# Merge weights issued ahead of two waits of the load queue in a one-core decoder step

**Profiler page.** One profiled execution on the slowest core, in us unless ns is written; L12 is line 12 of the kernel. 1 busy time (PEld: TensorE's weight loads), 2 busy tenths in 40 slices (PEclk: granted clock), 3 DMA queues, 4 the chain that ended last, 5 costly groups with the idle time before them and its releaser, 6 DMA issues.

```text
span 1819.8 us, 26366 instructions
## 1 busy us (share of the span) xinstructions
PE 1688.6 (93%) x8980; PEld 1117.9 (61%) x8980; DVE 579.6 (32%) x1495; ACT 458.6 (25%) x1040; POOL 297.6 (16%) x488
## 2 busy tenths in 40 slices
PE   5999789999999999879997889999999999999996
PEld 2854458577858778768886655454444444445465
DVE  1213750487047834200116721111111111111136
ACT  1313651455144433200002211111111111111124
POOL 0000110022001110000000522222222222222231
PEclk8999999999999999989998889999999999999998
DMA  9213451200211088474110459999999999999481
GB/s 400 82 47 109 178 189 47 93 31 23 94 53 43 4 331 347 162 287 170 58 70 24 163 206 407 415 409 400 399 402 406 407 396 388 391 383 381 193 368 61
DMA packets 57197, 410.31 MB, mean 225 GB/s; under 512 B 12955, under 2 KB 18716, under 8 KB 29986
## 3 DMA queue, kind: packets, MB, share of 16 engines
q1 hardware_dynamic: 36210, 365.65, 50.7%
q0 software_dynamic: 19184, 42.58, 6.1%
q10 hardware_dynamic: 1728, 1.05, 0.2%
HBM read 391.79 MB, written 42.07 MB: 238 GB/s over the span
## 4 chain that ended last, share of the span: by engine, by line
PE 68%; DMA 12%; DVE 10%; ACT 6%; issue 2%; POOL 2%; SPq 0%; PEld 0%; ACTq 0%; DVEq 0%; POOLq 0%; PEldq 0%
PE ps L957 12%; PE ps L1120 11%; PE ps L916 10%; DMA arena<-wexp 9%; PE ps L894 6%; PE ps L1125 5%; PE ps L1144 5%; PE ps L1151 3%; PE ps L997 3%; PE ps L865 2%; DVE arena L1627 2%; ACT arena L625 2%; ACT arena L627 2%; PE ps L1106 2%; DVE arena L1612 2%
## 5 line engine op out<-in xcount | busy, mean ns | idle before, releaser
L1120 PE MATMUL ps<-arena 128*128 128x512 f32 x592 | 264.0, 599 | 11.8 <-DMA arena<-wexp 10.2
L1120 PEld LDWEIGHTS ps<-arena 128*128 128x128 f32 x592 | 110.4, 192 | 152.1 <-issue 152.1
L916 PE MATMUL ps<-Hb,arena 128*128 128x260 f32 x768 | 174.1, 391 | 0.0
L916 PEld LDWEIGHTS ps<-Hb,arena 128*128 128x128 f32 x768 | 149.2, 195 | 24.5 <-ACT arena L1263 0.7
L2073 DVE TENSOR_TENSOR arena<-ps,arena 128x256 f32<-128x256 f32 x73 | 26.2, 359 | 417.7 <-ACT arena L1376 417.7
L1485 POOL DMA_INDIRECT yrows<-arena x72 | 74.3, 1031 | 426.8 <-issue 426.8
L957 PE MATMUL ps<-Hb,arena 128*128 128x260 f32 x512 | 125.3, 401 | 14.5 <-DMA arena<-wq 14.0
L1125 PE MATMUL ps<-arena 128*64 128x256 f32 x1152 | 132.3, 382 | 0.8 <-issue 0.7
L1144 PE MATMUL ps<-arena 128*128 128x512 f32 x288 | 129.6, 592 | 0.0
L2082 DVE COPY arena<-ps 128x512 f32<-128x512 f32 x108 | 74.7, 692 | 152.1 <-PE ps L1144 105.8
L957 PEld LDWEIGHTS ps<-Hb,arena 128*128 128x128 f32 x512 | 101.7, 200 | 32.9 <-DMA arena<-wq 14.6
(11 more groups left out here) (341 smaller groups left out, 2211.9 us busy)
## 6 DMA issues: line engine op xcount, KB each, us to landing
arena<-wexp SPq DMA_DIRECT2D x73, 2048.0 KB, 16.8
arena<-wq SPq DMA_DIRECT2D x44, 2048.0 KB, 8.2
arena<-wexp SPq DMA_DIRECT2D x72, 1024.0 KB, 19.6
arena<-yrows SPq DMA_DIRECT2D x4, 4096.0 KB, 22.1
arena<-st_in SPq DMA_DIRECT2D x8, 1024.0 KB, 10.1
Xb<-vs POOLq DMA_DIRECT2D x16, 512.0 KB, 9.7
st_out<-arena SPq DMA_DIRECT2D x8, 1024.0 KB, 9.6
Xb<-xT SPq DMA_DIRECT2D x2, 2080.0 KB, 17.9
```

Source lines behind the costliest of these rows:

```text
L916: mm = pe.matmul(ps[:, bank, 0:HALF], ring[:, q % 4, a, c, :], H[:, c, halves[b][0]:halves[b][1]], start=(c == 0), stop=(c == KC - 1))
L1120: mm = pe.matmul(ps[:, 0, :], xe[:, 0, c, :], GU[k % 4][:, c, :], start=(c == 0), stop=(c == KC - 1))
```

**Old kernel.**

| | before |
|---|---|
| device time, median of 3 | 1820.7 us (1820.6 to 1821.24) |
| span of the profiled execution | 1819.8 us |
| PE busy | 1688.6 us (93%) |
| DVE / ACT / POOL busy | 579.6 / 458.6 / 297.6 us |
| merge products (L957) on the chain that ended last | 12% of the span |

**Task.**

```python
def _token_mixer(h, s_gla, s_hgrn, ...):
    z = jnp.einsum('bld,de->ble', h, w_in)
    qa, ka, va, ga, gk_lr, qb, fb, ib, gb, ua, ub = _split_cols(z)
    ...
    oa, s_gla_new = _gated_linear_recurrence(...)      # states go in and come out per sample token
    oa = _rmsnorm(oa, gla_norm_w) * jax.nn.silu(ga...)
    ob, s_hgrn_new = _gated_linear_recurrence(...)
    ob = _rmsnorm(ob, hgrn_norm_w) * jax.nn.sigmoid(gb...)
    ya = jnp.einsum('ble,ed->bld', oa..., w_proj_a)
    yb = jnp.einsum('ble,ed->bld', ob..., w_proj_b)
    merged = jax.nn.sigmoid(ua) * ya + jax.nn.sigmoid(ub) * yb
    return jnp.einsum('bld,de->ble', merged, w_out), s_gla_new, s_hgrn_new
def _trunk(...):
    mix, sg, shh = _token_mixer(h, ...)
    x = _layernorm(DN_ALPHA * x + g1 * mix, ln1_g[l], ln1_b[l])
    h = x * (1.0 + sc2) + sh2
    ffn = _moe(h, ...)                                  # 64 experts, 8 per token, and a shared one
    x = _layernorm(DN_ALPHA * x + g2 * ffn, ln2_g[l], ln2_b[l])
```

**Change tried.** Quad 33 is issued right behind the store of the seventh sample token (b = 6), and no longer after a wait for the last stores of both store buffers. Quads 34, 35 and 36 are issued behind the eighth token's store, ahead of the wait for the sample norm and ahead of the second load of the activations. That wait and that load keep their order; each quad still waits for the slot that it overwrites. No work is added or removed.

```diff
                 sp.dma_start(st_out[b], snew[:, b % 2, :]).then_inc(s_so[b % 2], 16)
-                if b in (1, 3, 5):
-                    stream(30 + b // 2, 31 + b // 2)
-            for b in range(2):
-                sp.wait_ge(s_so[b], 64)
-            stream(33, 34)
+                if b in (1, 3, 5, 6):
+                    stream(*{1: (30, 31), 3: (31, 32), 5: (32, 33), 6: (33, 34)}[b])
+            stream(34, 37)
             sp.wait_ge(s_sn2, 6)
             sp.dma_start(Xb[:, :], xT).then_inc(s_x2, 16)
-            stream(34, NLOAD)
+            stream(37, NLOAD)
```

**Predicted.** TensorE was taken to set the pace except at two waits for weight quads. Waits of 14.0 us plus slow matmuls of 2.7 and 2.9 us gave 19.6 us saved, so 1801.1 us, between 1798.5 and 1804.5.

**After the run.** New time over old: 0.9874, so faster.

| | before | after |
|---|---|---|
| device time, median of 4 in one comparison | 1820.97 us (1820.6 to 1823.77) | 1798.83 us (1796.24 to 1802.22) |
| ratio, 95% interval | | 0.9874 (0.9858 to 0.9890), which is 1797.8 us against 1820.7 |
| span of the profiled execution | 1819.8 us | 1794.5 us |
| merge, first product to first output product | 643.2 to 900.8: 257.6 us | 641.1 to 878.6: 237.5 us |
| from there to the end | 919.0 us | 915.9 us |

The kernel is faster by 1.3%. "Merge" here is the time from the first merge product to the first output product behind them. Lines behind the change have numbers that are smaller by two: the merge products are L955, the output products L995, the wait for the norm L756.

The account below looks back on a forecast made before the run.

Parts of the forecast that it names:

- The third part: Merge, the 32 products behind the second wait: slow matmuls, 115.52 us against 112.6 us, 2.9 us to be won.
- The rival: Merge: quad 33's transfer delays the eighth answer, both waits return, about 1821 us; within 0.2% 0.03, slower 0.02.
- the last one of the sum: Behind the merge products: what follows hangs on them and should shift by as much, 19.6 us.

**Why the prediction was right in the merge and its range too narrow.**

**The cause of the gain.** The merge, from its first product to the first output product behind it, is bound by TensorE, and before the change TensorE stood still in it twice for late weights. Quad 33 was held by a wait for the last state stores, quad 34 by a wait for the sample norm and by 2 MB of activations in front of it. With all four loads ahead of these waits the merge took 237.5 us and not 257.6, and 237.6 when the changed kernel was run again: 20.1 us, which is the gain of the kernel. The prediction put this term at 19.6 us.

**Its parts.** The prediction counted 14.0 us of waits, 2.7 us for a slow product behind the first and 2.9 us for slow products behind the second. With quad 33 alone issued early the merge lost 8.5 us, with quads 34 to 36 alone 12.7 us, so each stop stands for itself. The third part was 0.4 us too small: it took a product at 3.52 us, read from one that ran between the stops. Without a stop, 35 products took 122.75 us, which makes 112.2 us for 32, so that the stretch of 115.52 us held 3.3 us. Nearly all of that was one product and not a slow run of 32: the first behind the second stop took 6.64 us, the next ones 3.51.

**What made the second stop.** With quad 33 early, and quads 34 to 36 behind the norm wait but ahead of the activations, the stop was 4.3 us; with the activations in front as well, 9.5 us. So moving the loads ahead of the activations alone does not close it. Leaving before the norm alone should have, by an estimate from the kernel in which only quad 33 was early: issued behind the eighth store, at about 745 and not 763.7 us, quad 34 would have landed by about 758 us even at its 12.50 us, and TensorE stopped for it at 766.7. By this estimate the activations cost something only because the quad left late. Loads ahead of the norm wait and still behind the activations were not tried.

**What the slow products are.** They are matmuls at a lower granted clock. While the product behind the first stop ran, 6.24 us, the clock was 0.60, and during the first product behind the second stop, 6.64 us, 0.54: mixtures of the two levels of 1.2 and 2.4 GHz. TensorE had stood still ahead of both. Behind them, and throughout the merge's second half once there were no stops, it was 1.00 and a product took 3.51 us. Some 6 of the 20 us came back that way, and a prediction by the waits alone would have said 14.

**The rival did not come.** The prediction's way to the other side was that quad 33's transfer would delay the values for the eighth token. The answers to the sample tokens kept their step, three products in 10.72 us between two of them as before, and no wait for weights is left.

**The step that failed** is the last one of the sum: what follows the merge should shift by as much, with nothing added for differences from one execution to the next, ahead of the merge or behind it. The range of 1798.5 to 1804.5 us around 1801.1 rests on that step, and its width is given no reason. The first comparison gave a ratio of 0.9874, or 1797.8 us against 1820.7, below the range; the median of its four times, 1798.83 us, lies just inside. Two of these four executions of the changed kernel took 1796.2 and 1796.7 us, the other two 1801.0 and 1802.2. The traced one of 1796.7 us was 2.1 us ahead when the merge began, where nothing had been changed, and won 3.1 us more behind it. The changed kernel run again did neither: its merge began at 643.9 us, and 919.2 us remained, against 643.2 and 919.0 of the kernel before; the ratio was 0.9887. So these 5.2 us are differences between executions of one program. The median of the changed kernel's eight timed executions is 1801.08 us, and of the nineteen of the kernel before that were timed in the comparisons with the changed versions 1821.24 us, 20.2 apart, which is what the merge gives. That the forecast of 1801.1 us meets this median is luck in part: the gain was put half a microsecond too low, and so was the time that it was taken from. The only times on view when the range was drawn were three of the kernel before that lay within 0.6 us; the nineteen lie between 1817.7 and 1825.2, and the eight between 1796.2 and 1802.9.

**What stays open.** Between the changed kernel's two traces the difference ahead of the merge arises from 203 to 390 us, and goes with the granted clock of the stretch from 180 to 280 us (0.98 against 0.93); why an execution is granted the one or the other was not tried. Of the 3.3 us by which these two traces differ behind the merge, 1.6 are there when the first expert products (L1118) begin, 162.5 and 164.1 us behind the merge's end; what makes them was not followed further. Whether quads 35 and 36 had to move along with quad 34 was not tried either. Whether a small part of the gain in the first comparison belongs to the change beyond the merge can't be told from times that spread this much.

**What to carry to other kernels.**

A queue that issues in program order makes every wait in its program a wait of all loads behind it: look in the load queue's timeline for loads whose buffer is long free and whose issue stands behind a wait for something else, or behind a large transfer that nobody needs yet. Price a stop of TensorE as the wait plus the slow product behind it; here that was 20.1 us for 14.0 us of waits. And before a range is drawn, the spread of single executions has to be known: three times that agree within 0.6 us did not show a spread of 7.5.

**What the runs showed of the hardware that was not expected.**

One program on one core, with the same data, took from 1817.7 to 1825.2 us, while the merge in it, where TensorE stops at the same places each time, repeated within 0.2 us in two traces. A part of such a spread goes with the stretch from 180 to 280 us, where small matmuls wait again and again for other engines (in the kernel before, between 203 and 265 us, four times for VectorE, 5.4 us, and four times for ScalarE, 4.7 us, among others): the granted clock there was 0.93 in one execution of the changed kernel and 0.98 in another, and the merge began at 643.9 and at 641.1 us. The Trainium skill, "TensorE: Matmul & The Clock Gate", Part 1, calls the number of slow matmuls at a kernel's start "run-variable" for one and the same kernel; the traces here show the like in the middle of a kernel, by those two clocks.

The price of a stop did not follow its length. Behind stops of 9.2, 9.5 and 4.3 us (in the kernel before, with quad 33 alone moved, and with quad 33 moved and quads 34 to 36 between the norm wait and the activations) the first product took 6.64, 5.31 and 6.33 us, at a granted clock of 0.54, 0.67 and 0.56. Behind it the clock was 1.00 and a product took 3.51 us in all three.
